# A hybrid decoder block on eight cores: bf16 casts of the second MLP weights moved, squares in pieces, x loaded ahead of the last values, and four of 24 PSUM copies per attention pass on ScalarE

## What was changed

- The 16 casts of the second MLP weights go from HBM to HBM, straight into the scratch tensor: units 0 to 5 in passes 8 to 10, units 6 to 9 in pass 11, units 10 to 15 during the tiles 8, 12, ..., 28 of block 0's first product. Block 0 then loads its weights from the scratch tensor, as the other blocks do. Rows of the scratch tensor are 2,112 elements apart.
- The squares of the mixed heads (one GpSimd operation of 128 x 4,096) are eight operations of 128 x 512.
- The loads of x for the first MLP block are issued ahead of the values of pass 11's dilation 16.
- Units 0, 2, 4 and 6 of every pass (all of dilation 1) are copied out of PSUM by ScalarE, with a semaphore of their own. Waits that counted VectorE's copies count 20 per pass, and the wait of VectorE's first addition is split by which units it reads.

```diff
@@ -94,7 +94,7 @@
     w1s = nc.dram_tensor("w1s", [8, 128, 2, 2112], BF16, kind="Internal").ap()
-    w2s = nc.dram_tensor("w2s", [2, 8, 128, 4, 512], BF16, kind="Internal").ap()
+    w2s = nc.dram_tensor("w2s", [2, 8, 128, 2112], BF16, kind="Internal").ap()
     kh = nc.dram_tensor("kh", [128, 4, 6, 512], BF16, kind="Internal").ap()
@@ -466,12 +466,6 @@
-    W2_N = {n: 16 * len([m for m in range(0 if n < 16 else 16, n + 1) if m % NW2 == n % NW2]) for n in range(128)}
-
-    def w2_arrived(eng, n):
-
-        eng.wait_ge((W2c_in if n < 16 else W2_in)[n % NW2], W2_N[n])
-
     def f1_bank(f):
@@ -516,6 +510,18 @@
         return P * 24 + pi * 8 + u
+
+    ACT_UNITS = (0, 2, 4, 6)
+    ACP_N = ticks([P * 24 + u for P in range(12) for u in ACT_UNITS])
+    ACC_N = ticks([U for U in range(288) if U not in ACP_N])
+    ACC_P = 24 - len(ACT_UNITS)
+
+    def unit_left(eng, U):
+
+        if U in ACP_N:
+            eng.wait_ge(acp_done, ACP_N[U])
+        else:
+            eng.wait_ge(acc_done, ACC_N[U])
@@ -631,7 +637,6 @@
             if P == 11:
-                load_values(P, 2)
                 break
@@ -664,17 +669,11 @@
             h, g = units2[u]
-            if n < 32:
-                sp.wait_ge(w2s_out[u % NW2], 16 * (u // NW2 + 1))
-                if u < NW2:
-                    sp.wait_ge(w2s_out[(n - NW2) % NW2], 16 * ((n - NW2) // NW2 + 1))
-            sp.wait_ge(ff2_mm, (n - NW2 + 1) * 4)
-            sp.dma_start(out=W2b[n % NW2][:], in_=w2s[h, g]).then_inc(W2_in[n % NW2], 16)
-
-        def store_w2(u):
-            h, g = units2[u]
-            w2_arrived(sp, u)
-            sp.dma_start(out=w2s[h, g], in_=W2b[u % NW2][:]).then_inc(w2s_out[u % NW2], 16)
+            if n < 16:
+                sp.wait_ge(w2s_out[u], 16)
+            if n >= NW2:
+                sp.wait_ge(ff2_mm, (n - NW2 + 1) * 4)
+            sp.dma_start(out=W2b[n % NW2][:].rearrange("p c n -> p (c n)"), in_=w2s[h, g, :, 0:2048]).then_inc(W2_in[n % NW2], 16)
@@ -691,6 +690,7 @@
             load_x(0, blk)
+        load_values(11, 2)
         sp.dma_start(out=g2bc[:], in_=g2_d).then_inc(g2_in, 16)
@@ -709,6 +709,8 @@
         store_att(11)
+        for u in range(NW2):
+            issue_w2(0, u)
         sp.wait_ge(att_out, 192)
@@ -722,18 +724,12 @@
             for u in range(NW2, 16):
-                if T == 0:
-                    if u == NW2:
-                        for u0 in range(NW2):
-                            store_w2(u0)
-                    store_w2(u)
-                else:
-                    issue_w2(T, u)
+                issue_w2(T, u)
                 if T < 7 and u < 9:
                     issue_w1(T + 1, u - NW2)
                 if u == 9 and T + 2 < 8:
                     sp.wait_ge(h1_done, (T + 1) * 16)
-                    sp.wait_ge(sq_done, T + 1)
+                    sp.wait_ge(sq_done, 8 * T + 8)
                     sp.dma_start(out=mixT[T % 2][:], in_=mixs[T + 2]).then_inc(mixT_in[T % 2], 16)
@@ -777,7 +773,7 @@
-            gp.wait_ge(acc_done, (Q + 1) * 24)
+            gp.wait_ge(acc_done, (Q + 1) * ACC_P)
             gp.dma_start(out=dn[0:64, :], in_=acc[Q % 2][64:65, 0, :].rearrange("o (x j) -> o x j", j=32)).then_inc(dn_in, 16)
@@ -805,21 +801,16 @@
-        def load_w2(u):
-            h, g = units2[u]
-            if u < NW2:
-                if u == 0:
-                    gp.wait_ge(attn_done, 96)
-            else:
-                gp.wait_ge(ff2_mm, (u - NW2 + 1) * 4)
-                gp.wait_ge(w2s_out[u % NW2], 16 * (u // NW2))
-            gp.dma_start(out=W2b[u % NW2][:], in_=w_ff2[h, g]).then_inc(W2c_in[u % NW2], 16)
+        def cast_w2(i):
+            h, g = units2[i]
+            gp.dma_start(out=w2s[h, g, :, 0:2048], in_=w_ff2[h, g].rearrange("p c n -> p (c n)")).then_inc(w2s_out[i], 16)
         def square_attn(T):
             gp.wait_ge(mixT_in[T % 2], 16 * (T // 2 + 1))
             if T > 0:
                 gp.wait_ge(fill_mm, FILL_IX[("sm", T - 1, 0, 0)] + 1)
-            gp.tensor_tensor(out=sq[:], in0=mixT[T % 2][:], in1=mixT[T % 2][:], op=ALU.mult).then_inc(sq_done, 1)
+            for c in range(8):
+                gp.tensor_tensor(out=sq[:, c, :], in0=mixT[T % 2][:, c, :], in1=mixT[T % 2][:, c, :], op=ALU.mult).then_inc(sq_done, 1)
@@ -876,8 +867,16 @@
                     cast_w1(P, a)
+            if 8 <= P < 11:
+                for a in range(2):
+                    gp.wait_ge(bias_done, P * 24 + 12 + 4 * a)
+                    cast_w2(2 * P - 16 + a)
+            if P == 11:
+                gp.wait_ge(bias_done, 264 + 5)
+                cast_w2(6)
+                cast_w2(7)
             if P == 10:
-                gp.wait_ge(sq_done, 1)
+                gp.wait_ge(sq_done, 8)
             if P >= 1:
@@ -885,10 +884,14 @@
             if P == 11:
+                cast_w2(8)
+                cast_w2(9)
                 gp.wait_ge(attn_done, 88)
                 square_attn(1)
         for T in range(8):
             for f in range(32):
+                if T == 0 and f >= NF and f % 4 == 0:
+                    cast_w2(8 + f // 4)
                 square_relu(T, f)
@@ -896,12 +899,6 @@
                     broadcast_reciprocals(11)
-                if T == 0 and f == NF + 14:
-                    for u in range(NW2):
-                        load_w2(u)
-            if T == 0:
-                for u in range(NW2, 16):
-                    load_w2(u)
             if T + 2 < 8:
@@ -1005,7 +1002,7 @@
                 T = k[1]
-                pe.wait_ge(sq_done, T + 1)
+                pe.wait_ge(sq_done, 8 * T + 8)
                 for b in range(4):
@@ -1076,7 +1073,7 @@
             if U >= 2:
-                pe.wait_ge(acc_done, U - 1)
+                unit_left(pe, U - 2)
             vb = vaug[pi]
@@ -1089,7 +1086,7 @@
                 if f1_bank(f) in (4, 5):
-                    pe.wait_ge(acc_done, 288)
+                    pe.wait_ge(acc_done, 12 * ACC_P)
                 else:
@@ -1103,7 +1100,7 @@
             h, g = units2[u]
-            w2_arrived(pe, n)
+            pe.wait_ge(W2_in[n % NW2], 16 * (n // NW2 + 1))
             if h == 0:
@@ -1252,6 +1249,13 @@
+        def copy_sums(P, u):
+            U = unit_ix(P, 0, u)
+            act.wait_ge(pv_mm, U + 1)
+            if P > 1:
+                act.wait_ge(attn_done, P * 8 - 8)
+            act.copy(out=acc[P % 2][:, :, u * 256:(u + 1) * 256], in_=ps[:, 4 + U % 2, :].rearrange("p (h n) -> p h n", h=2)).then_inc(acp_done, 1)
+
         def fold_gain(i):
@@ -1325,6 +1329,8 @@
                     exp(P1, k1 // 8, k1 % 8)
+            if k in ACT_UNITS:
+                copy_sums(P, k)
             items = slot_fill(P, k)
@@ -1480,13 +1486,19 @@
             U = unit_ix(P, pi, u)
+            if U in ACP_N:
+                return
             gi, half = divmod(u, 2)
             v.wait_ge(pv_mm, U + 1)
-            if pi == 0 and u == 0 and P > 1:
+            if pi == 0 and P > 1:
                 v.wait_ge(attn_done, P * 8 - 8)
-            if pi > 0 and u == 0:
-                v.wait_ge(acc_done, U)
+            if pi == 1 and u < 2:
+                v.wait_ge(acp_done, ACP_N[max(x for x in ACP_N if x < P * 24 + 4 * u + 4)])
+            if pi == 1 and u == 0 and 24 * P + 7 not in ACP_N:
+                v.wait_ge(acc_done, ACC_N[24 * P + 7])
+            if pi == 2 and u == 0:
+                v.wait_ge(acc_done, ACC_N[U - 1])
             q = 2 * half
```

More of the change, by code:

```diff
@@ L272, in build_program @@
     w1s_out = [sem("w1s_out%d" % i) for i in range(8)]
-    w2s_out = [sem("w2s_out%d" % i) for i in range(NW2)]
+    w2s_out = [sem("w2s_out%d" % i) for i in range(16)]
     ks_out = [sem("ks_out%d" % i) for i in range(2)]
@@ L277, in build_program @@
     qk_mm, exp_done, bias_done, pv_mm, acc_done = sem("qk_mm"), sem("exp_done"), sem("bias_done"), sem("pv_mm"), sem("acc_done")
+    acp_done = sem("acp_done")
     attn_done = sem("attn_done")
@@ L289, in build_program @@
     W2_in = [sem("W2_in%d" % i) for i in range(NW2)]
-    W2c_in = [sem("W2c_in%d" % i) for i in range(NW2)]
     ff1_mm, relu_done, aT_done, ff2_mm, h2_done = sem("ff1_mm"), sem("relu_done"), sem("aT_done"), sem("ff2_mm"), sem("h2_done")
```

## The program it belongs to

```python
h = x                                                  # (4, 8192, 1024) float32
proj = rms_norm(h, norm1_g) @ w_in                     # q, k, v: 12 heads of 64; u, z: 4 groups of 64
# attention: for each (window, dilation) of (128,1), (512,4), (2048,16)
#   p = exp(scores + alibi), l = sum(p), o = p @ v / l; the three are combined with weights l / sum(l)
attn = mixture_of_dilations(q, k, v, slopes)
gmlp = chunked_spatial_gating(u, z, ln_g, ln_b, w_s, b_s)
mixed = concat(rms_norm(attn, attn_out_g), rms_norm(gmlp, gmlp_out_g))
h = h + mixed @ w_out
h = h + square(relu(rms_norm(h, norm2_g) @ w_ff1)) @ w_ff2     # 1024 -> 4096 -> 1024
return rms_norm(h, final_norm_g)
```

## Baseline

| what | before |
|---|---|
| time, median of 3 runs (lowest to highest) | 1849.39 us (1847.52 to 1851.86) |
| the profiled execution: its time, its span | 1851.73 us, 1850.7 us |
| spans of the 8 cores | 1832.3 to 1850.7 us |
| busy over the span: TensorE, VectorE, ScalarE, GpSimd | 92%, 45%, 42%, 33% |
| 435 to 475 us (attention), busy of 40 us: TensorE, VectorE, ScalarE | 35.96, 35.98, 29.15 us |
| 878 to 1000 us, TensorE busy, granted clock | 102.48 of 122 us, 0.92 |
| 1000 to 1837 us, TensorE busy, granted clock | 835.27 of 837 us, 1.00 |
| TensorE's waits for VectorE's copies and adds of PSUM, 12 passes | 40.7 us |
| length of a pass (two passes from 400.60 to 476.60 us) | 38.0 us |
| one copy of PSUM into the accumulator, VectorE | 0.68 us |

### One profiled run, no edit

How to read it: one execution, slowest core, us unless ns; L and a number is a source line. 1 busy time by engine, 2 the same in 40 slices (tenths; PEclk the granted TensorE clock), 3 DMA queues, 4 the chain that set the end, 5 groups by cost and what they waited for, 6 DMA issues and landing times.

```text
span 1850.7 us, 33190 instructions; the slowest of 8 cores (1832.3 to 1850.7 us)
## 1 busy us (share of the span) xinstructions
PE 1708.7 (92%) x11460; PEld 888.2 (48%) x11460; DVE 841.6 (45%) x1122; ACT 771.8 (42%) x1361; POOL 604.6 (33%) x517
## 2 busy tenths in 40 slices
PE   3999999998899888699879999999999999999997
PEld 1565554655555555354334444444444444444443
DVE  3666653989998899645014123032041241230102
ACT  3766754877677786243013123133032132231311
POOL 2122212145534455344124234234143152341330
PEclk8999999999999999899989999999999999999999
DMA  9766647588898865646985553742753465536343
GB/s 217 198 177 170 172 112 196 146 200 217 214 227 224 217 205 164 181 150 139 234 223 189 187 180 112 239 160 86 233 190 131 169 227 154 177 147 206 125 136 114
DMA packets 156753, 330.70 MB, mean 179 GB/s; under 512 B 72800, under 2 KB 90656, under 8 KB 153904
## 3 DMA queue, kind: packets, MB, share of 16 engines
q1 hardware_dynamic: 144176, 283.54, 47.9%
q0 software_dynamic: 12416, 45.03, 13.3%
HBM read 301.44 MB, written 62.59 MB: 197 GB/s over the span
## 4 chain that ended last, share of the span: by engine, by line
PE 74%; DMA 12%; DVE 4%; issue 4%; POOL 3%; ACT 2%; SPq 0%; DVEq 0%; ACTq 0%; POOLq 0%
PE ps L1042 23%; PE ps L1118 21%; PE ps L961 7%; PE ps L1022 6%; PE ps L1003 4%; PE ps L1085 4%; PE ps L936 3%; POOL att L802 3%; DMA rec<-recs 2%; DMA dn<-acc 2%; DMA w2s<-W2b 2%; PE ps L952 2%; PE ps L1066 2%; DMA xt<-x_own 2%; DMA W2b<-w_ff 2%
## 5 line engine op out<-in xcount | busy, mean ns | idle before, releaser
L1118 PE MATMUL ps<-W2b,aT 128*128 128x512 bf16 x2048 | 449.8, 382 | 19.5 <-DMA W2b<-w_ff 19.5
L1042 PE MATMUL ps<-hn2T,W1b 128*128 128x512 bf16 x1984 | 444.4, 382 | 1.7 <-ACT rl L1289 1.7
L829 POOL TENSOR_TENSOR aT<-rl 128x512 bf16<-128x512 f32 x256 | 274.4, 1082 | 456.6 <-ACT rl L1289 456.5
L1253 ACT ACTIVATE P<-ps 128x1024 bf16<-128x1024 f32 x288 | 279.1, 1021 | 133.1 <-PE ps L1066 132.8
L1118 PEld LDWEIGHTS ps<-W2b,aT 128*128 128x128 bf16 x2048 | 201.4, 99 | 266.6 <-issue 29.2
L1042 PEld LDWEIGHTS ps<-hn2T,W1b 128*128 128x128 bf16 x1984 | 194.3, 98 | 236.1 <-issue 13.1
L1523 DVE TENSOR_TENSOR h<-h,ps 128x512 f32<-128x512 f32 x64 | 44.0, 688 | 536.0 <-PE ps L1118 536.0
L1289 ACT ACTIVATE rl<-ps 128x512 f32<-128x512 f32 x256 | 151.5, 597 | 289.5 <-PE ps L1042 249.4
L1478 DVE TENSOR_TENSOR P<-P,wt 128x1024 bf16<-128x1024 bf16 x288 | 244.4, 864 | 36.0 <-ACT P L1253 33.4
L1085 PE MATMUL ps<-P,vaug 128*128 128x128 bf16 (+1 forms) x1920 | 178.3, 232 | 44.3 <-DVE acc L1505 22.6
L1295 ACT ACTIVATE junkc<-h 128x512 bf16<-128x512 f32 x64 | 40.3, 630 | 429.1 <-DVE h L1523 422.0
(11 more groups left out here) (96 smaller groups left out, 1372.8 us busy)
## 6 DMA issues: line engine op xcount, KB each, us to landing
W1b<-w1s SPq DMA_DIRECT2D x62, 1024.0 KB, 9.6
W2b<-w2s SPq DMA_DIRECT2D x112, 512.0 KB, 8.5
vaug<-vs SPq DMA_DIRECT2D x12, 1536.0 KB, 9.8
xt<-x_own SPq DMA_DIRECT2D x32, 512.0 KB, 5.2
h<-x_res SPq DMA_DIRECT2D x32, 512.0 KB, 8.1
out<-ot SPq DMA_DIRECT2D x32, 512.0 KB, 7.1
vs<-vst SPq DMA_DIRECT2D x48, 288.0 KB, 3.0
rec<-recs POOLq DMA_DIRECT2D x24, 512.0 KB, 6.9
```

Source lines behind the costliest of these rows:

```text
L829: gp.tensor_tensor(out=aT[:, f, :], in0=rl[n % 2][:], in1=rl[n % 2][:], op=ALU.mult).then_inc(aT_done, 1)
L1042: m = pe.matmul(ps[:, bk, :], lhsT=W1b[w1_buf(n)][:, c, cc * 128:(cc + 1) * 128], rhs=hn2T[T % 2][:, c, :], start=c == 0, stop=c == 7)
L1118: m = pe.matmul(ps[:, blk, :], lhsT=aT[:, f, blk * 128:(blk + 1) * 128], rhs=W2b[n % NW2][:, cc, :], start=g == 0 and cc == 0, stop=g == 7 ...
L1253: act.activation(out=P2[U % 4][:], in_=ps[:, sA:sA + 2, :], func=AF.Exp).then_inc(exp_done, 1)
```

## Measured

Run time went down by 1.4%.

| what | before | changed |
|---|---|---|
| median (lowest to highest, 4 runs each) | 1850.62 us (1847.52 to 1852.65) | 1828.18 us (1826.38 to 1829.18) |
| ratio to before, 95% interval | | 0.9862 (0.9835 to 0.9888) |
| span of the profiled execution, slowest core | 1850.7 us (core 0) | 1828.1 us (core 4) |
| mean of the eight cores' spans | 1842.6 us | 1819.6 us |

A forecast was written before the change was run, and what follows sets the result against it. TensorE was taken to bound the kernel nearly everywhere, so its standstills were counted. The terms -25 -4 +1 -4 +6 = -26 us gave 1823 us, with a range of 1808 to 1837 us.

The forecast's parts named there:

- The casts: Block 0's second MLP product: casts made in attention and the first product end TensorE's waits for weights; -25 us.
- The last round of sums behind casts 10 and 11: GpSimd's queue in block 0's first product: casts issued just ahead of the last sums and reciprocals delay the chain; +6 us.
- The copies on ScalarE: Attention's 12 passes: four copies per pass leave VectorE, but GpSimd's round takes over; -4 us, mostly in the first pass.
- Squares in pieces: GpSimd's round in attention: squares of the mixed heads split into pieces lengthen it; +1 us.
- x ahead of the values: Loads before block 0's MLP: x issued ahead of 1.5 MB of values shortens the chain; some -4 us.

The follow-up runs named there:

- short round: Changed kernel with GpSimd's eight scalings of 64 x 512 per pass made four of 128 x 512, upper half from the wrong plane; ratio 0.9814 to before.

## Looking back

### Why the prediction was right, and which of its steps missed

The forecast was -26 us, to 1823 us; measured were 1828.18 against 1850.62 us, a ratio of 0.9862 (0.9835 to 0.9888). The main cause is the second MLP weights of the first block. Before the change they went through five buffers by cast and store one behind the other, and the block's second product took 80.8 us (mean of the cores); with the casts made ahead it takes 55.3 us. With the casts alone added to the kernel before, the whole kernel stood at 0.9875 (0.9856 to 0.9894), the same as the full change within the intervals.

- *The casts, forecast -25 us: right.* The size was read as 81.2 us less 16 undisturbed units of 3.47 us; it came out at -25.5 us. On the slowest cores TensorE went from 62.48 busy of 82 us at a granted clock of 0.90 to 55.74 of 56 us at 1.00. So 19.5 us of the gain were waits for weights, and 6.7 us came with the higher clock; the sum by undisturbed units held both.
- *The last round of sums behind casts 10 and 11, forecast +6 us: right in kind, a little large.* From the second of its two fetches to the first scaling it took 27.4 us in place of 23.1 (mean of the cores), and the rest of the first product 67.7 us in place of 63.4, +4.3 us. With those two casts issued earlier the round took 22.9 us and the stage 62.9 us. VectorE works its list in order and waits at the reciprocals (14.2 us in place of 9.6 us for the fetched sums), so what TensorE needs from it comes later. The fetch landed after 2.8 us before, 7.2 us in the changed kernel and 3.7 us with the two casts earlier (means of the cores), although the core's DMA moved more in that moment with the casts earlier (340 GB/s) than in the changed kernel (246 GB/s). The Trainium skill, "DMA: Bandwidth & Descriptors", section "Anatomy of one DMA — SWDGE (gpsimd) path", fits 2.0 us plus bytes over 436 GB/s to a transfer of GpSimd's queue, an estimate of about 2.0 us for 8 KB; the traces have more than that in each of these kernels, and most behind a cast, so here what stands ahead in the queue counts for more than the size. The Trainium skill, in the same page's section "Queues, rings and completion order", says of the queues of SyncE and ScalarE that each DMA engine consumes a ring's descriptors in order; the times on GpSimd's queue agree with such an order there.
- *The copies on ScalarE, forecast -4 us, mostly in the first pass: this step missed; they brought nothing.* Pass 0 took 36.0 us before and 36.1 us after, passes 1 to 8 305.1 and 305.5 us. Half of the reasoning held, that GpSimd's round (37.9 us before, 38.6 us after) takes over in the middle passes. In the chain of waits from 360 to 660 us the four legs of the round make up 77% with the copies on ScalarE and 49% with them on VectorE (means of the cores, on one chip), and the copies brought no time; with its scaling cut from 13.4 to about 6 us six passes fell from 225.1 to 215.4 us. That cut also shortens the time in which GpSimd and VectorE hold each other up, so the length of the round is the likely cause and not the only one possible. The other half did not hold: pass 0 has no such round, but VectorE does not set it either. From 315 to 355 us of the kernel before TensorE was busy 39.66 of 40 us and VectorE 34.24. With the shortened round the six passes took 215.4 us with and 215.6 us without the copies. The forecast also read the 40.7 us that TensorE waited before as waits for the copies; 22.6 us of them were waits for adds, which stay on VectorE. Over the 12 passes TensorE waited 41.1 us for copies and adds before and 41.2 us after (means of the cores).
- *Squares in pieces, forecast +1 us: they cost more in pass 10 and give it back in pass 11.* In pass 9 they took 9.82 in place of 7.22 us of GpSimd's time. Cut at TensorE's own weight loads, pass 10 took 47.4 to 48.6 us in the five runs with pieces and 44.8 to 45.4 us in the three with whole squares; pass 11 took 72.0 to 73.8 us with pieces and 76.6 to 77.5 us whole. The two together took 119.4 to 122.4 us with pieces and 121.8 to 122.7 us whole.
- *x ahead of the values, forecast -4 us: this step missed.* It took one wait off, and the next one grew. With the squares whole, pass 11 took 77.0 us with x ahead and 76.6 us with x behind, on one chip: TensorE's wait for the sums with x fell from 5.3 to 1.1 us, and its wait for the normed tiles behind them grew from 13.6 to 17.3 us. That pair differs in the copies on ScalarE too, which cost 1.6 us in pass 11 in another pair, so by an estimate about 1 us may be left for x. A pair that differs in x and the pieces alone has 1.7 us less in passes 10 and 11 (121.9 and 120.2 us), and 0.2 us more in attention as a whole. The forecast counted the load of x on the chain and not what the chain would rest on next. In the changed kernel, cut at GpSimd's fetches, pass 11 went from 76.6 to 73.0 us, but passes 9 and 10 went from 81.7 to 84.6 us. Why pass 11 is shorter with the pieces was not traced.

From the first to the last product with the values, attention took 499.4 us before and 499.2 us after. The forecast had -7 us in it, from the copies, the squares and x; measured are -0.2 us. With -25.5 us for the second product, +4.3 us ahead of it and -1.5 us behind it, which the forecast left out and which was not traced, the sum is -22.9 us, against -23.0 us of the mean span. That the forecast of -26 us lies only 3 us from it owes something to luck: the 6.8 us missing in attention were in part made up by the three other differences, 0.5, 1.7 and 1.5 us.

### What to carry to other kernels

What a product loses to waits for its operands can be read as its length less its undisturbed rate, here 81.2 less 55.5 us, and taking the waits away gave that back. Before relieving an engine with a high busy share, look for a loop of latencies (fetch, reciprocal, store, broadcast, scale) that is as long as the stage itself: here each turn of 37.9 us started with no idle time in passes of 38 us, and the relief was lost. A wait that is taken off the chain is worth only what the next wait does not take up, as with x here. Cut stages at the engine that bounds them, and sum neighbouring stages, before a gain in one of them is believed. And do not issue a large cast just ahead of a small transfer on the same queue when an engine that works in order stands waiting for it.

### What the runs showed of the hardware

- 128 x 4,096 bf16 squares on GpSimd took 7.0 to 7.7 us as one operation, in attention and in the MLP (kernel before, all cores). As eight operations they took 8.0 us in the MLP and 9.5 to 11.1 us in attention, where VectorE was at work beside them (changed kernel).
- Behind a cast of 512 KB (as bf16) on GpSimd's queue an 8 KB fetch landed after 7.2 us in place of 2.8 us, means of the cores.
- Scaling on GpSimd took 11.7 to 14.0 us for eight operations of 64 x 512 (changed kernel) and 4.9 to 6.5 us for four of 128 x 512 (short round): an operation on half the partitions took no less.
- While GpSimd scales, about half of VectorE's bias products take 1.5 to 1.8 us in place of 0.69. Its timeline in the changed kernel:

```profile
451.50 0.69 DVE L1484 TENSOR_TENSOR P<-P,wt 128x1024 bf16<-128x1024 bf16 x1
452.42 1.63 DVE L1484 TENSOR_TENSOR P<-P,wt 128x1024 bf16<-128x1024 bf16 x1 [0.22 <-ACT P L1250]
```

The first ends before the scaling starts at 452.23 us. The second starts while the first scaling operation of 1.26 us runs, to 453.49 us, and ends at 454.05 us. The Trainium skill, "SBUF — State Buffer", section "SBUF: two separate sides", describes an exclusive lock between GpSimd and a VectorE operation with two SBUF inputs, the loser blocking; the pair of lines agrees with it in kind, for the second ends 0.56 us behind the scaling operation, near the 0.69 us of an undisturbed one.
